# The order of expert tiles over four weight slots, changed for the first eight tiles

### What is the reference?

```python
eid = g_idx[:, None] * EXPERTS_PER_GROUP + top_i        # 2 of 16 experts for each token
...
for e in range(N_EXPERTS):
    a = jax.nn.silu(t @ w_gate[e]) * (t @ w_up[e])      # 1024 -> 512, twice
    y = y + gates[:, e:e + 1] * (a @ w_down[e])         # 512 -> 1024
```

### What was edited?

The first eight tiles are taken as two of slot 0, two of slot 1, two of slot 2, two of slot 3; from the third tile of each slot on, the turns are as they were. The initial loads go to the tiles numbered 0, 2, 4 and 6 of the new order, and the loop loads the next tile of the same slot (`following`) in place of the tile four places on.

```diff
-    return [(slot * PER + pos, slot) for pos in range(PER) for slot in range(NSLOT) if slot * PER + pos < NTILE - 1]
+    return ([(slot * PER + pos, slot) for slot in range(NSLOT) for pos in range(2)] +
+            [(slot * PER + pos, slot) for pos in range(2, PER) for slot in range(NSLOT) if slot * PER + pos < NTILE - 1])
+
+def next_of_slot():
+    order = [slot for _, slot in moe_tiles()]
+    return [next((n for n in range(i + 1, len(order)) if order[n] == order[i]), None) for i in range(len(order))]
...
+    following = next_of_slot()
...
         load_gu(0)
         load_dn(0)
-        load_gu(1)
+        load_gu(2)
...
-        load_dn(1)
-        load_gu(2)
+        load_dn(2)
+        load_gu(4)
...
-        load_dn(2)
+        load_dn(4)
...
-        load_gu(3)
+        load_gu(6)
         gather(5)
-        load_dn(3)
+        load_dn(6)
         for i, (a, slot) in enumerate(tiles):
             if i >= 1 and i - 1 + NH < n_sent:
                 gather(i - 1 + NH)
-            if i + NSLOT < n_sent:
+            if following[i]:
                 po.wait_ge(gu_mm, gu_mm.no(i, 1))
-                load_gu(i + NSLOT)
-            if i >= 1 and i - 1 + NSLOT < n_sent:
+                load_gu(following[i])
+            if i >= 1 and following[i - 1]:
                 po.wait_ge(down_mm, down_mm.no(i - 1, 1))
-                load_dn(i - 1 + NSLOT)
+                load_dn(following[i - 1])
```

### What did one profiled run look like?

One profiled execution on the slowest core, in us unless ns is written; L12 is line 12 of the kernel. 1 busy time (PEld: TensorE's weight loads), 2 busy tenths in 40 slices (PEclk: granted clock), 3 DMA queues, 4 the chain that ended last, 5 costly groups with the idle time before them and its releaser, 6 DMA issues.

```text
span 1292.3 us, 20335 instructions; the slowest of 8 cores (1269.4 to 1292.3 us)
## 1 busy us (share of the span) xinstructions
PE 1020.9 (79%) x7042; PEld 540.9 (42%) x7133; DVE 526.6 (41%) x872; ACT 605.2 (47%) x969; POOL 229.8 (18%) x269
## 2 busy tenths in 40 slices
PE   2899999988988888877999789916789999999100
PEld 1454445444555555543444235513344444444000
DVE  1444433354443443434654347781222222222354
ACT  2456888665657667662444573302223333333000
POOL 1011000000000000000000000025434444441442
PEclk9899999999989899898999799958999999999655
DMA  9594996656669999999836601139979886765797
GB/s 209 128 202 76 116 127 101 122 103 146 100 136 130 131 118 124 127 114 134 91 74 98 85 1 58 61 116 302 387 246 338 281 288 231 283 201 193 224 321 266
DMA packets 51714, 212.89 MB, mean 165 GB/s; under 512 B 14458, under 2 KB 15258, under 8 KB 39328
## 3 DMA queue, kind: packets, MB, share of 16 engines
q0 software_dynamic: 33568, 152.37, 59.6%
q1 hardware_dynamic: 15408, 50.37, 11.9%
q10 hardware_dynamic: 2640, 8.85, 1.7%
HBM read 332.92 MB, written 88.34 MB: 326 GB/s over the span
## 4 chain that ended last, share of the span: by engine, by line
PE 64%; DMA 14%; DVE 9%; issue 6%; ACT 4%; POOL 2%; another core or an unknown queue 0%; DVEq 0%; ACTq 0%; SPq 0%; POOLq 0%
PE ps L1040 11%; PE ps L809 8%; PE ps L923 8%; PE ps L900 7%; PE ps L1064 6%; DMA mixT<-yrows,idxy 5%; PE ps L948 4%; PE ps L876 3%; PE ps L871 3%; PE ps L782 3%; DMA mixT<-wgu,idxw 2%; DMA big<-x 2%; DVE sq L1370 2%; DMA big<-wvp 2%; PE ps L879 2%
## 5 line engine op out<-in xcount | busy, mean ns | idle before, releaser
L1143 ACT ACTIVATE et<-ps 128x1024 bf16<-128x1024 f32 x240 | 209.6, 895 | 106.5 <-PE ps L876 49.6
L900 PE MATMUL ps<-big,et 128*128 128x129 bf16 x1632 | 139.7, 227 | 27.0 <-DVE aux L1351 26.3
L900 PEld LDWEIGHTS ps<-big,et 128*128 128x128 bf16 x1632 | 104.6, 101 | 60.9 <-issue 59.5
L923 PE MATMUL ps<-wrall,mixT 128*128 128x512 bf16 x499 | 119.9, 392 | 11.4 <-DVE big L1385 6.4
L809 PE MATMUL ps<-mixT,wrall 128*128 128x512 bf16 x501 | 119.5, 379 | 2.1 <-DVE big L1324 1.5
L1081 ACT ACTIVATE et<-big 128x1024 bf16<-128x1024 f32 x50 | 52.7, 1055 | 115.1 <-DVE big L1385 92.6
L1207 ACT ACTIVATE rs<-ps 128x1024 bf16<-128x1024 bf16 x47 | 48.1, 1023 | 96.8 <-PE ps L1025 78.9
L1324 DVE SCALAR_TENSOR_TENSOR big<-ps,par_sb,rs 128x512 bf16<-128x512 f32 x64 | 48.0, 751 | 80.5 <-ACT rs L1131 80.4
L1551 DVE COPY bt<-ps 128x512 bf16<-128x512 bf16 x47 | 19.9, 424 | 148.8 <-PE ps L1048 148.8
L923 PEld LDWEIGHTS ps<-wrall,mixT 128*128 128x128 bf16 x512 | 50.1, 100 | 71.6 <-issue 18.9
L1216 ACT ACTIVATE sq<-ps 128x512 bf16<-128x512 f32 x47 | 28.1, 597 | 101.9 <-PE ps L1040 88.8
(11 more groups left out here) (224 smaller groups left out, 1721.5 us busy)
## 6 DMA issues: line engine op xcount, KB each, us to landing
wgu<-w_exp POOLq DMA_DIRECT2D x32, 1024.0 KB, 17.2
big<-x SPq DMA_DIRECT2D x32, 512.0 KB, 12.4
wdn<-w_exp POOLq DMA_DIRECT2D x16, 1024.0 KB, 17.7
yrows<-big SPq DMA_DIRECT2D x32, 512.0 KB
out<-big ACTq DMA_DIRECT2D x16, 512.0 KB, 9.1
yrows<-kTc SPq DMA_DIRECT2D x15, 512.0 KB
wrall<-wqk POOLq DMA_DIRECT2D x16, 256.0 KB, 10.2
hrows<-aux SPq DMA_DIRECT2D x16, 256.0 KB, 2.0
```

What stands on the lines that cost most here:

```text
L900: m = e.matmul(acc(c, t), lhsT=et[:, c, (i - i0) * 128:(i - i0 + 1) * 128], rhs=vaug[:, j, PAIRS[p][c], 0:129], start=(j == 0 and (t == 0 ...
L923: i = e.matmul(ps[u % ring], lhsT=mixT[:, c, t * 128:(t + 1) * 128], rhs=wsl[:, c, :], start=(c == 0), stop=(c == 7))
L1143: e.activation(out=et[:, :, 0:ncol], in_=psS[k % 2][:, :, 0:ncol], func=AF.Exp).then_inc(exp_done.at(p, n), 1)
```

### How long did it take before?

| | before |
|---|---|
| median of 3 runs | 1289.8 us (1287.63 to 1296.94) |
| profiled execution, its own time | 1294.48 us |
| its span (core 6, the slowest) | 1292.3 us |
| spans of cores 0 to 7 | 1273.3, 1280.8, 1277.4, 1289.8, 1280.6, 1269.4, 1292.3, 1290.1 us |
| TensorE matmul busy on core 6 | 1020.9 us (79%) |
| VectorE, ScalarE, GpSimd busy on core 6 | 526.6, 605.2, 229.8 us |
| share of the chain that ended last | TensorE 64%, DMA 14%, VectorE 9% |

### What was expected?

It took the first eight tiles as bound by the weight loads' DMA queue at 334 GB/s. Tile 1 late (5.5 us), three second tiles (15) and a clock fall (2.6) made some 20 us: 1309 us, 8 in 10 between 1299 and 1321.

### Did it help?

Change in run time: +3.1%.

With the change the kernel takes 1332.67 us (median of 4 runs), beside 1292.19 us for the kernel before (4 runs): a ratio of 1.0309, with a 95% interval of 1.0256 to 1.0362. It is slower by 40 us. Runs in which the cores of one die ran at a lower clock than the others are in the medians but left out of every ratio (here one, of 1415.55 us; the other three took 1330.97 to 1333.30).

What follows compares the result with a forecast made beforehand.

Steps and rivals of the forecast that it cites:

- the wait at tile 1: Core 6, first eight tiles: tile 1's load queues behind slot 3's down load, so it starts near 908 instead of 891; 5.5 us lost by tile 8.
- the empty loads of second tiles after tile 1: Second tiles' loads that move nothing, after tile 1: the forecast sum gave them no term.
- a second tile with bytes: Second tile whose expert differs: 2.1 MB take 6.3 us plus 1 us issue, 2.7 us covered; about 5 us each, three on core 6.
- the early waits that vanish: Core 6, waits before tiles 7 and 8 in the kernel before, 3.81 and 1.22 us; slots 1 to 3 get two tiles of time.
- a slow product: TensorE's clock falls one more time, adding 2.6 us (6.21 against 3.62).
- The other side: Empty loads return at once, few second tiles change expert: about 10 us vanish, ending at 1280 us; faster by over 1% 0.07.

### Why was the prediction wrong in size?

The prediction was slower, 1309 us with a range of 1299 to 1321; measured were 1332.67 us beside 1292.19. In what follows a second tile is the second one of its slot, taken right behind the first, and an empty load is one whose rows all point out of bounds, so that it moves nothing. The direction and the wait at tile 1 were right, the size was half of what it should have been: 20 us against 40. Two steps failed: the empty loads of second tiles after tile 1 were put at nothing, and a second tile with bytes was priced at 5 us. The terms of the prediction for core 6 were 5.5 us (tile 1 late by 17 us, less the early waits that vanish), 15 us for three second tiles with bytes and 2.6 us for a slow product; they add up to 23.1 us, of which it carried some 20 on. In the same terms the 39.5 us that core 6 lost from tile 0 to tile 8 are 3.9 for the first, 9.0 for the empty loads after tile 1 and 26.6 for the other two.

**The main cause.** A weight slot can be loaded again only when its tile is done with it. In the old order three other tiles (about 19 us at 6.34 us each) lie between that moment and the slot's next tile; with two tiles in a row there is none, so a second tile's loads can be waited for from their issue on, in a queue that works off what was issued earlier first. With the loads of the four second tiles left out and the new order kept, eight tiles took 51.4 to 52.4 us on every core, against 83.0 to 102.7 with the change: the order itself is harmless, the second tiles' loads are the whole loss of that stretch. On core 6, the slowest, the 39.5 us between tile 0 and tile 8 divide so:

- from 63.2 to 51.5 us (-11.7) by the waits of the kernel before, which are gone without second loads (9.8 of it goes in the old order too, when these loads are left out there);
- from 51.5 to 76.1 us (+24.6) by waiting for second loads that move nothing (all four were issued and waited for, with their rows kept out of bounds);
- from 76.1 to 102.7 us (+26.6) by the bytes of the three second tiles that have some.

**Tile 1's start: right.** The prediction had tile 1 start 17 us late, since its load, though empty, stands behind the first loads of the other slots. It came 16.7 us late (23.55 us after tile 0 instead of 6.88), and 22.5 to 26.0 us after tile 0 on all cores. That the cause is the place in the queue is shown: with slots 2 and 3 loaded behind tile 1's load, tile 1 started 2.35 us after its load was issued, instead of 17.64. The Trainium skill, "DMA: Bandwidth & Descriptors", section "SWDGE vs HWDGE vs iDMA" with its part "Two DMAs through the same engine are not ordered", says that only one queue is allocated for GpSimd's DMAs, and that in one queue of a DMA engine descriptors start in order, though it promises no order of their ends; the traces agree with the start in order, with the 17.64 and 2.35 us.

**What an empty load costs after tile 1: put at nothing.** The prediction's sum had no term for it and gave no reason. The down load of a second tile is issued behind the gate and up load of the slot's third tile, and where that one has bytes the down product waits: 5.43 us on core 6 for a down load that moved nothing. Of the 24.6 us, tile 1's own wait makes 15.6; the other 9.0 are slower matmuls after it (1.4), that down product's step (6.4) and small ones (1.1). Cores 0, 4, 5 and 7 show it without any bytes: with the second tiles' loads forced empty their queues moved the same bytes (within 0.32 MB) and eight tiles took the same time (within 3 us), so these loads were empty all along. There the change cost 26.4 to 34.5 us in the eight tiles, 16.5 to 18.4 of it at tile 1 and 8.2 to 16.6 after it.

**Second tiles with bytes: mis-sized.** The number of three was right: up to tile 8 core 6's weight queue moved 26.53 MB with the change and 18.14 with the second tiles' loads empty, which is three gate and up loads and two down loads. The step "about 5 us each, 15 us with three such slots" counted 2.1 MB of gate and up weights, 7.3 us with the issue, against 2.7 us that the rest of the tile covers. The bytes measured 26.6 us, of which the first of the three slots had 4.9, the other two 10.2 and 10.7 (0.8 lay around tile 1); with the empty load in front of the first one, each slot's two steps took 10.6 to 11.4 us more than two steps of 6.34. The prediction missed the second wait, for the down load of the tile before (4.51 us, then 3.41 us for the gate and up weights of tile 5; 4.03 and 5.02 before tile 7).

**TensorE's clock: mis-sized.** One more slow product, 2.6 us, was put in. In the stretch from 900 to 910 us no matmul ran and the granted clock was 0.50, the lower level of 1.2 GHz; sixteen matmuls after such waits took 5.12, 5.30 and 5.52 us instead of 3.62. That is 1.5 + 1.7 + 1.9 = 5.1 us on three gate and up products, the down products of 3.57 and 3.08 us beside 1.89 had some more, and it all lies within the terms above.

**The other side: fell.** The prediction's way to a faster kernel was that empty loads come back at once. That held only with nothing ahead in the queue (2.35 us, with the DMA engines at 0.01 of their time); at tile 1 the queue was full. What the change could win was small besides: the old order without second loads needs 1.0 to 4.7 us more for eight tiles than the new one without them, and its time was 0.9994 of the kernel before (0.9966 to 1.0022).

**Why moving loads did not help.** With the loads of tile 1 alone left out, the wait turned up at tile 3 (its step grew to 15.6 to 26.9 us) and the ratio to the kernel before was still 1.0263. With the down load issued ahead of the third tile's weights, a wait of 6.56 us at a down product became one of 8.87 us at the next gate and up product, and the ratio was 1.0339. With slots 2 and 3 loaded behind tile 1's load, tile 1 came in time, but tile 1's down product then waited 17.91 us, and the ratio was 1.0255. In a queue that works in order, a load moved ahead makes another late; what the new order lacks is time between a slot's release and its next use.

Open: after tile 8 core 6 lost 5.7 us more, 6.7 of it in the step to tile 9, where a down load of 8.53 us stands on the chain, as at the tiles before. The stretch from the last tile on was 12.1 us shorter on core 6 after the change, without which its span would have grown by more than 36.8 us. No run was made for that, but the traces have a pattern: in the four kernels in which core 6 came to its last tile 23 to 35 us behind core 7 (the change, and it with tile 1's load left out, with the down loads first, with slots 2 and 3 behind), both cores took 89.6 to 92.6 us from there to the end; in the other four they came within 6 us of each other and took 97.1 to 102.3. That the two hinder each other there is not shown.

### What carries over to other kernels?

Where buffers are refilled in place, order the work so that a buffer's next use is as many steps away as its load needs; two uses in a row left the refill only the rest of one tile here (2.7 us), and that cost 26.4 to 34.5 us on cores whose refills were all empty. A load that moves nothing still has a place in the queue, and a wait for its semaphore is a wait for everything issued ahead of it: leave it out, or issue it several uses ahead (with three tiles between, empty loads cost 0.2 and 0.4 us on two cores), but don't count it as free. The Trainium skill, "Trainium Kernel Development and Optimization", section "Best Practices", puts it as "Double-buffer for performance: Overlap DMA with compute"; two stretches of 10 us here show its loss as 8.56 us of TensorE beside a DMA share of 0.16, and then 3.71 beside 1.03.

### What did the runs show of the hardware?

An indirect load whose rows all point out of bounds took 2.35 us from its issue to the start of the matmul that waited for it when the queue was empty (1.00 us of it GpSimd's own), and 17.64 us behind the first loads of the other slots. It is not left out of the queue either: up to tile 8 core 6's queue had 4064 packets with the change, 4062 with the second tiles' loads empty (8.39 MB less) and 3056 without these loads, so an empty load sends as many packets as a full one. And up to the first expert tile, where nothing had changed, single cores differed by up to 14 us between executions (core 0: 875.81 and 889.40 us), which is a third of the effect measured here: one core's whole span in one execution is no measure of a change, and a stretch that begins and ends inside the changed part keeps that scatter out; how far the stretch itself scatters between executions no run here shows.
